# Column sums of the adaLN vectors between gate pieces, branch weights ahead of adaLN tiles, pooling weights scaled early

**Trace summary.** The page is one execution under the profiler, slowest core; times in us unless marked ns, Lnnn a source line. Parts: engine busy times, 40 slices in busy tenths (PEclk is TensorE's granted clock), DMA queues, the critical chain, the costliest instruction groups (busy, mean ns, idle before and its releaser), DMA issues.

```text
span 1856.5 us, 26120 instructions
## 1 busy us (share of the span) xinstructions
PE 1763.9 (95%) x10306; PEld 1016.1 (55%) x10306; DVE 899.4 (48%) x1087; ACT 393.7 (21%) x477; POOL 0.9 (0%) x5
## 2 busy tenths in 40 slices
PE   1979999999999999999999999999999999999996
PEld 1868747786777677687444444444444443434342
DVE  5876766866757644457432333333233332323334
ACT  3010014432322333334211101111011111101011
POOL 0000000000000000000000000000000000000000
PEclk8989999989989999999999999999999999999998
DMA  9996597779868945355699999999999999999995
GB/s 374 386 387 257 191 378 291 295 274 351 303 249 317 339 151 212 148 189 237 247 422 422 422 422 422 422 422 422 423 421 422 422 422 422 422 423 421 422 422 237
DMA packets 137004, 641.92 MB, mean 346 GB/s; under 512 B 8578, under 2 KB 8706, under 8 KB 76674
## 3 DMA queue, kind: packets, MB, share of 16 engines
q1 hardware_dynamic: 136256, 637.08, 86.2%
q10 hardware_dynamic: 562, 2.55, 0.4%
q0 software_dynamic: 144, 1.70, 0.2%
HBM read 639.20 MB, written 2.10 MB: 345 GB/s over the span
## 4 chain that ended last, share of the span: by engine, by line
PE 68%; DMA 24%; DVE 6%; ACT 1%; issue 1%; SPq 0%; DVEq 0%; ACTq 0%
DMA ring<-in_exp_w 19%; PE ps L925 16%; PE ps L889 6%; PE ps L658 5%; PE ps L659 5%; PE ps L660 5%; PE ps L628 5%; DVE r_m L1296 4%; PE ps L912 3%; PE ps L867 3%; PE ps L571 3%; PE ps L584 3%; DMA ring<-in_branch_w 2%; DMA ring<-in_ada_w 2%; PE ps L753 2%; PE ps L754 2%
## 5 line engine op out<-in xcount | busy, mean ns | idle before, releaser
L925 PE MATMUL ps<-ring 128*64 128x512 f32 x2048 | 464.8, 596 | 5.8 <-DMA ring<-in_exp_w 5.8
L925 PEld LDWEIGHTS ps<-ring 128*64 128x64 f32 x2048 | 143.1, 137 | 291.7 <-issue 291.7
L1664 DVE TENSOR_TENSOR r_h<-r_h,ps 128x1024 f32<-128x1024 f32 x124 | 145.8, 1218 | 205.8 <-PE ps L912 205.8
L659 PE MATMUL ps<-g_lo,h_hi 128*128 128x512 f32 x512 | 201.7, 394 | 0.0
L1637 DVE TENSOR_TENSOR r_c<-ps,scale 128x512 f32<-128x512 f32 x65 | 44.7, 688 | 292.6 <-PE ps L867 291.7
L1209 ACT ACTIVATE r_m<-ps 128x512 f32<-128x512 f32 x32 | 19.1, 597 | 697.7 <-PE ps L925 697.7
L658 PE MATMUL ps<-mix_hi,h_hi 128*128 128x512 f32 x384 | 157.9, 411 | 0.0
L1095 ACT ACTIVATE mix_hi<-ring 128x1024 fp32r<-128x1024 f32 x96 | 101.7, 1062 | 261.1 <-PE ps L660 261.1
L1403 DVE TENSOR_TENSOR g_lo<-ring,mix_hi 128x1024 fp32r<-128x1024 f32 x96 | 117.5, 1225 | 77.7 <-ACT mix_hi L1095 76.9
L660 PE MATMUL ps<-mix_hi,h_lo 128*128 128x512 f32 x384 | 151.6, 395 | 0.0
L867 PEld LDWEIGHTS ps<-r_c,xparts 128*128 128x128 bf16 x3120 | 108.8, 118 | 50.9 <-issue 49.5
(11 more groups left out here) (267 smaller groups left out, 1745.8 us busy)
## 6 DMA issues: line engine op xcount, KB each, us to landing
ring<-in_exp_w SPq DMA_DIRECT2D x320, 1024.0 KB, 20.2
ring<-in_w_in SPq DMA_DIRECT2D x40, 2048.0 KB, 10.1
r_b<-in_exp_w SPq DMA_DIRECT2D x64, 1024.0 KB, 22.1
ring<-in_ada_w SPq DMA_DIRECT2D x24, 2048.0 KB, 18.7
ring<-in_ada_w SPq DMA_DIRECT2D x48, 1024.0 KB, 5.1
ring<-in_w_o SPq DMA_DIRECT2D x8, 2048.0 KB, 7.7
ring<-in_w_in SPq DMA_DIRECT2D x12, 1024.0 KB, 14.9
ring<-in_branch_w SPq DMA_DIRECT2D x6, 2048.0 KB, 9.7
```

The lines of the kernel that those rows point to most:

```text
L659: mm(ps[:, b + t, :], h, lo[:, cols], start=False, stop=False)
L925: last = mm(ps[m * NWIN:(m + 1) * NWIN, 2, :], xe[:, k, :], chunk(2 * c + m)[:, kk * F:(kk + 1) * F], start=(k == 0), stop=(k == KT - 1))
L1664: V.tensor_tensor(x1n, x1n, ps[:, (6, 4)[b]:(6, 4)[b] + 2, :].rearrange("p b n -> p (b n)"), ALU.add).then_inc(added, 1)
```

**Timings so far.**

- median of the runs: 1859.48 us
- the profiled execution: 1858.33 us, of which the span from first to last instruction is 1856.5 us
- mean granted TensorE clock: 0.981 of full speed
- PE matmul busy: 1763.9 us, 95%
- DVE busy: 899.4 us, 48%
- ACT busy: 393.7 us, 21%
- read from HBM: 639.20 MB, 345 GB/s over the span
- gate stage: from 291 us to about 772 us of the span
- expert passes: from about 898 us to 1835 us

**Computes.**

```python
mod = c @ ada_w[l] + ada_b[l]                     # c is (1, 2048), ada_w (2048, 6*2048)
sh1, sc1, gt1, sh2, sc2, gt2 = jnp.split(mod, 6, axis=-1)
h = modulate(rmsnorm(x, norm1_g[l]), sh1, sc1)
u = h @ w_in[l]                                   # branch inputs, then 4 * 2048 gate columns
y_a = pool_mixer(...)                             # ends: y = einsum(p, pool_w); return y * pool_scale
y_b, y_c, y_d = ...                               # each 512 wide, times a 512 x 2048 output weight
gates = jax.nn.sigmoid(u[..., OFF_G:]).reshape(b, s, N_BRANCH, d)
merged = gates[0] * y_a + gates[1] * y_b + gates[2] * y_c + gates[3] * y_d
x = x + gt1[:, None, :] * (merged @ w_o[l])
h2 = modulate(rmsnorm(x, norm2_g[l]), sh2, sc2)
x = x + gt2[:, None, :] * hier_moe(h2, ...)       # 32 experts, weights streamed from memory
```

**Modification.** Three things are moved; the arithmetic is the same.

- The column sums of an adaLN vector are cut into four groups of four matmuls. `sum_ada(g - 1, i)` is now called inside `gate_unit(g, 0)`, behind pieces i = 0 to 3. This holds for gt1 too, whose sum stood ahead of the gate stage. DVE's `save_mod` is put behind the fifth `gate_low` of the unit (i = 4), and the vector's four first tiles, which had stood at i = 1, 3, 5, 7 of unit j = 0, are now used at i = 4, 5, 6, 7 (`ada_step`). DVE's preparation of the gt1 rows (`diag`, line 1478) moves to the same place in g = 3.
- In SP's order the branch weights stand ahead of the unit's adaLN tiles, behind one load of gate weights. They still wait for the branch output of the unit before.
- The pooling weights and their scale are loaded behind `load_gt1(1)`, ahead of the loads of unit 5, and DVE scales them before it splits h, ahead of the gate stage.

```diff
@@ SP: ahead of the gate stage
             load_gt1(1)
+            sp.dma_start(slot(BW)[:, 0:2048].rearrange("p (q n) -> p q n", q=4),
+                         pool_w.rearrange("q c n -> c q n")).then_inc(bw_in, 16)
+            sp.dma_start(slot(BW)[:, 2048:4096],
+                         pool_scale.rearrange("(o d) -> o d", o=1).broadcast_to([P, D])).then_inc(ps_in, 16)
@@ SP: gate stage, loops over g, j, i (i = 0, 1)
                             gate_w(g, x)
+                        if g > 0 and j % 2 == 0 and i == 0:
+                            sp.wait_ge(y_done, 4 * g + j)
+                            sp.dma_start(slot(BW).rearrange("p (k n) -> p k n", k=4),
+                                         br_v[g - 1, :, :, j * MIX:(j + 2) * MIX]).then_inc(bw_in, 16)
                         if g < N_BRANCH - 1:
                             ada_tiles(g, 4 * j + 2 * i, 2)
-                        if i == 0 and g == 0 and j == 0:
-                            sp.dma_start(slot(BW)[:, 0:2048].rearrange("p (q n) -> p q n", q=4),
-                                         pool_w.rearrange("q c n -> c q n")).then_inc(bw_in, 16)
-                            sp.dma_start(slot(BW)[:, 2048:4096],
-                                         pool_scale.rearrange("(o d) -> o d", o=1).broadcast_to([P, D])
-                                         ).then_inc(ps_in, 16)
-                    if g > 0 and j % 2 == 0:
-                        sp.wait_ge(y_done, 4 * g + j)
-                        sp.dma_start(slot(BW).rearrange("p (k n) -> p k n", k=4),
-                                     br_v[g - 1, :, :, j * MIX:(j + 2) * MIX]).then_inc(bw_in, 16)
@@ PE
-            pe.wait_ge(acc_step, ADA1)
-            for k in range(KT):
-                last = mm(ps[:, 6, k:k + 1], acc[:, k * P:(k + 1) * P], ones[:, 0:1], start=True, stop=True)
-            last.then_inc(summed, 1)
+            def sum_ada(g, piece):
+                if piece == 0:
+                    if g >= 0:
+                        pe.wait_ge(y_saved, 4 * g + 3)
+                    pe.wait_ge(acc_step, ADA1 + 16 * g + 16)
+                for k in range(4 * piece, 4 * piece + 4):
+                    part = acc_k[:, k // 4, k % 4, :] if 0 <= g < 2 else acc[:, k * P:(k + 1) * P]
+                    last = mm(ps[:, 6, k:k + 1], part, ones[:, 0:1], start=True, stop=True)
+                if piece == 3:
+                    last.then_inc(summed, 1)
@@ PE: gate_unit(g, j)
                     last.then_inc(g_used, 1)
+                    if j == 0 and i < 4:
+                        sum_ada(g - 1, i)
@@ PE: behind the last unit of g = 0, 1, 2
-            sum_ada(g)
@@ DVE
+            def ada_step(g, j, i):
+                if j == 0 and i >= 4:
+                    ada_one(g, i - 4)
+                elif j > 0 and i % 2 == 1:
+                    ada_one(g, 4 * j + i // 2)
+            v.wait_ge(bw_in, 16)
+            v.wait_ge(ps_in, 16)
+            V.tensor_tensor(slot(BW)[:, 0:2048], slot(BW)[:, 0:2048], slot(BW)[:, 2048:4096], ALU.mult
+                            ).then_inc(pw_ready, 1)
             v.wait_ge(h_split, 1)
@@ DVE: g = 0 (g = 1, 2, 3 alike, with save_mod(SH2 + g - 1, 6))
-            save_mod(GT1, 6)
                     gate_low(0, 8 * j + AHEAD + i)
-                    if i % 2 == 1:
-                        ada_one(0, 4 * j + i // 2)
-                if j == 0:
-                    v.wait_ge(bw_in, 16)
-                    v.wait_ge(ps_in, 16)
-                    V.tensor_tensor(slot(BW)[:, 0:2048], slot(BW)[:, 0:2048], slot(BW)[:, 2048:4096], ALU.mult
-                                    ).then_inc(pw_ready, 1)
+                    if j == 0 and i == 4:
+                        save_mod(GT1, 6)
+                    ada_step(0, j, i)
```

More of the change, by code:

```diff
@@ L682, in _ @@
                 last.then_inc(y_done, 1)
[L684 to L693, removed]
             def turn_merged(j):
@@ L1432, in _ @@
                                 tmp[n % 2].rearrange("p (t d) -> p t d", t=TT), ALU.mult).then_inc(y_saved, 1)
-            save_mod(SH2, 6)
             def branch_gate(g, last):
@@ L1443, in branch_gate @@
                             wo_low(x - 32)
-                        if not last and i % 2 == 1:
-                            ada_one(g, 4 * j + i // 2)
+                        if j == 0 and i == 4:
+                            save_mod(SH2 + g - 1, 6)
+                            if last:
+                                v.wait_ge(mod_ready, 8)
+                                V.tensor_tensor(diag, ident.unsqueeze(1).broadcast_to([P, KT, P]),
+                                                mod[:, GT1, :].unsqueeze(2).broadcast_to([P, KT, P]), ALU.mult
+                                                ).then_inc(diag_ready, 1)
+                        if not last:
+                            ada_step(g, j, i)
                     if last and j > 0:
@@ L1474, in _ @@
                 branch_gate(g, False)
[L1475 to L1479, removed]
             branch_gate(N_BRANCH - 1, True)
```

**Effect.** The kernel now needs 0.68% less time.

The changed kernel took 1846.26 us (median of four runs, 1845.22 to 1848.53) against 1859.69 for the kernel before on the same chip: 13.4 us less by the medians, ratio 0.9932 with a 95% interval of 0.9916 to 0.9948, which is 12.6 us. The forecast was 1845.5 with a range of 1840 to 1851. The profiled execution took 1845.22 us, its span 1843.4.

The account below looks back on a forecast made before the run. PE, busy 95%, was taken as the bound, each microsecond won before the gate stage's end counting for the whole kernel. 7.3 + 7.0 + 5.4 - 2.2 - 3.5 = 14.0 us less gave 1845.5 us, range 1840 to 1851.

Parts of the forecast that it names:

- Stop for the pooling weights: PE's one stop for scaled pooling weights at the first branch output goes by scaling them early: 4.3 us less.
- Clock behind it: The slow clock on PE's work behind the stop for pooling weights goes: 3.0 us less.
- Branch weights: Gate stage: four waits for branch weights, 6.0 us, and slower starts of 16 matmuls behind them go: 7.0 us less.
- the sums: Sums dealt between pieces: a 0.3 us stop and the slow clock behind both strided sets go, 5.4 us less.
- the 7.2 us of the forecast: Each strided set of sums keeps its own matmul time of 7.2 us when dealt out.
- New stop at the tile: Sixth piece of j = 2, g = 1 and 2: DVE waits 6.1 us for a tile, PE stops 1.1 us each.
- gt1 sum: Moved from PE's idle time ahead of the gate stage onto the path: 3.5 us more.
- rival B: Clock falls in the dealt sums of both strided sets: 27 us more, 1872.5 us; chance 0.04.
- Rival A: New 3.3 us idle time ahead of the gate stage drops the clock: 3.0 us more, 1848.5 us; chance 0.27.
- Rival C: Tile 8 lands 5.3 us later, served together with gate weights, stopping PE in two places: 1856.1 us; chance 0.08.
- Rival D: Stop at the first branch output stays, now for the stored gt1 vector: 7.3 us gain missing, 1852.8; chance 0.03.

Follow-up runs that it names:

- the pooling part alone: Kernel before with only the pooling weights and scale loaded and scaled early: 1853.85 us, ratio 0.9970.
- Issuing the tiles first: Changed kernel with adaLN tiles 8 and 9 issued ahead of the wait for the branch output in j = 2: 1843.80 us, ratio 0.9914.
- the second trace of before: Kernel before, unchanged, profiled in a second execution; its median was 1859.69 us beside the changed kernel.
- the side-by-side sums: Kernel before with sh2 and sc2 sums reading weights side by side, so channels come out in another order: 1850.71 us, ratio 0.9961.
- the five kernels in which sums are dealt out: Changed kernel 1846.26 us; with gt1 sum ahead 1843.09; tiles 8 and 9 first 1843.80; both 1839.69; sums side by side 1839.59.
- the second traces: Second profiled executions of the kernel before and the changed kernel; gt2 sum and unit took 33.84 and 32.46 us.
- the sums part: Changed kernel with SP's old order and pooling weights scaled at their old place, so only the dealt sums remain: 1876.94 us, ratio 1.0100.
- the fastest kernel of the study: Changed kernel with gt1 sum ahead of the gate stage and tiles 8 and 9 first, fastest computing the whole reference: 1839.69 us, ratio 0.9898.
- the first four experiments: Pooling part alone 1853.85 us, branch order alone 1857.46, dealt sums alone 1876.94, changed with gt1 sum ahead 1843.09; kernel before beside them 1858.12.

**Why the prediction was right, and where it wasn't.**

The forecast was 14.0 us less; measured were 13.4 by the medians, and 13.7 and 14.0 in the units of the table. That it comes so close is in part luck, as the steps show:

- **Stop for the pooling weights, 4.3 us.** Gone whole, also alone. Nothing else was late.
- **Clock behind it, 3.0 us.** Gone in the changed kernel. With the pooling part alone falls in other places took back some 2 of the 3 us on average, by the estimate above.
- **Branch weights, 7.0 us.** All four stops and slow starts went. In unit j = 0 of g = 1 and 2 this and the sums were to bring 9.5 us; measured 10.1 and 10.0. The sums themselves became shorter: four groups of 1.64 are 6.6 us instead of 7.6 and 7.2. The restart of dense work takes most of that back: the first matmul behind a group takes 0.33 or 0.34 us and not 0.23, and a unit with four groups is 7.2 us longer than one without (35.85 against 28.64). So the 7.2 us of the forecast came out right by two changes that nearly cancel.
- **New stop at the tile, 1.1 us twice.** The step held to the detail: DVE waited 5.4 and 6.4 us (forecast 6.1), PE 0.5 and 1.5. Issuing the tiles first brought 2.5 us for the pair, against 2.2 in the sum.
- **gt1 sum, 3.5 us.** The groups are 4 x 0.79 = 3.2 us, but with the slower first matmul behind each the sum costs 3.8 us on the path (27.58 against 23.75, the clock up in both). The term was 0.3 too small.
- **Clock in the dealt sums (rival B).** It stayed up in all traces. My reason for it was not good. I took the gt2 sum, 3.47 us at full clock, as evidence; the second trace of before and the side-by-side sums show the clock falling behind just that. What does carry it is seven traces of the five kernels in which sums are dealt out and the branch weights come in time. The skipped falls behind the gt2 sum are a gain that the sum didn't have: 1.4 us in the second traces, none in the first.
- **Rival A** wasn't an alternative to the forecast but happens in some executions. It fell in three of five traces with this idle stretch, so 0.27 was too low. It cost 1.6 us (29.19 against 27.58) and not 3.0: in the second trace the clock was 1.00 from 287 to 290.9 and low for some 3.4 us from there, where it was low for 5.9 us behind the idle stretch ahead of 136.6 (0.40 x 7.40 / 0.5; there eight one-column matmuls stood between idle times of 2.9 and 1.3 us). Why it came back sooner stays open. The changed kernel's four runs, 1845.2 twice, 1847.3 and 1848.5, would fit a forecast that holds in some and the rival in others; only the first was profiled, with the clock up. The page TensorE: Matmul & The Clock Gate of the Trainium skill (section "Why this matters for your kernels") calls an idle gap the danger; here 3.3 us of it dropped the clock in three of five traces, and 2.5 us did in the second trace of before and with the pooling part alone (16 matmuls in 8.83 us).
- **Rival C** fell: the tile landed 10.0 and 11.0 us behind its issue, the gate weights issued a microsecond later 16.9 us behind theirs, so in order by the trace's landing times. **Rival D** fell: the gt1 vector was stored at 308.7, 9 us ahead of the branch output.

The weak step was to read the clock's behaviour from one execution. That it was harmless is luck: the errors had both signs.

**What to carry to other kernels.**

Where several engines' orders are coupled through one queue, price each part alone and with the others: the sums part is worth minus 18.8 us alone and belongs to the fastest kernel of the study. A block of one-column matmuls between two dense stretches costs its own time and a fall of the clock that comes in some executions only; dealt out in groups of 0.8 to 1.6 us between 2.7 us of dense work it costs its own time and about 0.2 us more for each group, with no fall in any trace here. Before work is moved off an idle stretch, ask what will fill the stretch: here the old place of the gt1 sum was free.

**What the hardware showed beyond that.**

- Reading matmul weights with a stride of four float32 (16 bytes) doubles the time of a one-column matmul: 1.64 us against 0.79 for eight records, 7.24 against 3.47 for 32. The Trainium skill, SBUF — State Buffer, section "Specifications (TRN2)", gives lines of 16 bytes that want two hits each for full bandwidth; the traces agree, as far as this one stride goes. The clock matters little to it: with the clock up throughout a record takes 1.64 / 8 = 0.205 us, in the old block, whose mean clock was 0.69 (522.06 to 529.30), 7.24 / 32 = 0.226.
- Where TensorE's clock falls isn't a property of the kernel alone. The same kernel before lost nothing behind its 3.46 us sum ahead of the gate stage in one trace and 1.7 us in the next, and of sixteen matmuls behind a stop of 2.5 us it made 7.13 us and 8.83. Its 17 runs beside the first four experiments spread over 4.5 us, and their mean clocks go with that: 0.981 in the fastest seven, 0.978 or 0.979 in the slowest five.
